# GpSimd makes the low part of the second weight tile behind each norm; its loads of the modulation units are written out

### Which function is being tuned?

```python
def first_block(x, c, ...):
    for l in range(2):
        mod = (silu(c) @ ada_w[l] + ada_b[l])          # 9 vectors of 1024: shift, scale, gate of 3 sublayers
        x = residual_add(x, swiglu(modulate(x, ...)), ...)
        x = residual_add(x, token_mixer(modulate(x, ...)), ...)
        x = residual_add(x, swiglu(modulate(x, ...)), ...)

def modulate(x, g_pre, shift, scale):
    return rms_norm(x, g_pre) * (1 + scale) + shift

def residual_add(x, y, g_post, gate, res_w):
    return x + res_w * (1 + gate) * rms_norm(y, g_post)

def second_block(x, ...):                              # plain: x = x + mixer(rmsnorm(x)); x = x + swiglu(rmsnorm(x))
```

### Which lines change?

Three things. (1) At the end of `sublayer_begin` VectorE no longer makes the low part of tile N+1, except in front of the very first sublayer; it waits for `lo_ready` instead. (2) GpSimd makes that low part in the nine other places, with the same subtraction over the whole tile, as soon as the high part of the tile is there (`hi_ready`) and the low part of the tile in front (`lo_ready`). (3) So that these nine can stand at their places in GpSimd's program, the loop over the unit loads is written out: the same 126 loads with the same waits, 32 up to the first norm, 18 in the mixer, 22 in the second feed-forward layer, and so on.

```diff
@@ sublayer_begin (VectorE)
-                split_low()
+                if T.n["lo_ready"] == 1:
+                    split_low()
+                else:
+                    T.n["hi_ready"] += 1
+                    v.wait_ge(*T.next("lo_ready"))
@@ block.gpsimd
-            with g.Fori(0, (ADA_UNITS - 16) // 2 - 1) as turn:
...
-            g.wait_ge(sems["block1_over"], 1)
-            for l in range(DEPTH):
-                if l:
-                    g.wait_ge(sems["mix_done"], l)
+            issued = [0]
+
+            def units(used):
+                for n in range(issued[0], min(used, ADA_UNITS - 18)):
+                    g.wait_ge(sems["ada_used"], n + 1)
+                    g.dma_start(adat[:, n % 2, :], ada[18 + n]).then_inc(sems[f"ada_full{n % 2}"], 16)
+                issued[0] = used
+
+            def second_low(tile):
+
+                slot = tile % RING
+                g.wait_ge(sems["hi_ready"], tile + 1)
+                g.wait_ge(sems["lo_ready"], tile)
+                g.tensor_tensor(wlo[:, slot, :], raw[:, slot, :], whi[:, slot, :].bitcast(F32), ALU.subtract)\
+                    .then_inc(sems["lo_ready"], 1)
...
+            for layer in range(DEPTH):
+                for used, at in ((32, FFN_TILES), (50, FFN_TILES + MIX1_TILES), (72, B1_TILES)):
+                    units(72 * layer + used)
+                    if (layer, used) == (DEPTH - 1, 72):
+                        g.wait_ge(sems["block1_over"], 1)
+                        block2_load(0)
+                        causal(0)
+                    second_low(layer * B1_TILES + at + 1)
+            for layer in range(DEPTH):
+                at = DEPTH * B1_TILES + layer * B2_TILES
+                g.wait_ge(sems["mix_done"], layer + 1)
+                if layer < DEPTH - 1:
+                    block2_load(layer + 1)
+                    second_low(at + MIX2_TILES + 1)
+                    causal(layer + 1)
+                    second_low(at + B2_TILES + 1)
+                else:
+                    g.dma_start(final_row, final_in.partition_broadcast(P)).then_inc(s_fnorm, 16)
+                    second_low(at + MIX2_TILES + 1)
```

More of the change, by code:

```diff
@@ L2419, in _, with block2_load, causal @@
             g.dma_start(blk[:, 0:N_BLOCK1], block1_in[:, 0:N_BLOCK1]).then_inc(s_blk1, 16)
-            with g.Fori(0, (ADA_UNITS - 16) // 2 - 1) as turn:
[L2421 to L2424, removed]
-            g.wait_ge(sems["block1_over"], 1)
-            for l in range(DEPTH):
-                if l:
-                    g.wait_ge(sems["mix_done"], l)
+            issued = [0]
[10 more added lines that the diff above has]
+                    .then_inc(sems["lo_ready"], 1)
+            def block2_load(l):
                 g.dma_start(blk[:, 0:N_BLOCK2], block2_in[l]).then_inc(s_blk2, 16)
+            def causal(l):
                 g.wait_ge(s_blk2, 16 * (l + 1))
@@ L2434, in _ @@
                                 channel_multiplier=-1).then_inc(sems["wt_ready"], 1)
-            g.wait_ge(sems["mix_done"], DEPTH)
-            g.dma_start(final_row, final_in.partition_broadcast(P)).then_inc(s_fnorm, 16)
+            for layer in range(DEPTH):
[17 more added lines that the diff above has]
+                    second_low(at + MIX2_TILES + 1)
 PI2 = (6.28125, 2029.0 / 2 ** 20, 2 * math.pi - 6.28125 - 2029.0 / 2 ** 20)
```

### What did one profiled run look like?

One profiled execution on the slowest core, in us unless ns is written; L12 is line 12 of the kernel. 1 busy time (PEld: TensorE's weight loads), 2 busy tenths in 40 slices (PEclk: granted clock), 3 DMA queues, 4 the chain that ended last, 5 costly groups with the idle time before them and its releaser, 6 DMA issues.

```text
span 2304.6 us, 38375 instructions
## 1 busy us (share of the span) xinstructions
PE 2242.3 (97%) x14760; PEld 2007.8 (87%) x14760; DVE 1632.8 (71%) x2331; ACT 1234.9 (54%) x1729; POOL 75.0 (3%) x143
## 2 busy tenths in 40 slices
PE   3999999999999999999999999999999999999999
PEld 2888999988888888999988889899888898898888
DVE  7888777678778887677685667666756676667655
ACT  4444567564446446585554465656544555565443
POOL 0100000000000100000000000000000000000000
PEclk9999999999999999999999999999999999999999
DMA  8887465547666875655555546334555463344552
GB/s 321 298 290 270 166 226 178 199 159 282 253 239 218 284 282 187 221 189 215 192 202 198 182 160 207 147 128 166 195 186 183 150 240 140 137 165 176 190 187 104
DMA packets 79509, 467.32 MB, mean 203 GB/s; under 512 B 10080, under 2 KB 10800, under 8 KB 33168
## 3 DMA queue, kind: packets, MB, share of 16 engines
q1 hardware_dynamic: 58480, 389.12, 47.2%
q0 software_dynamic: 19312, 71.74, 8.8%
q10 hardware_dynamic: 1584, 4.62, 0.5%
HBM read 458.56 MB, written 1.05 MB: 199 GB/s over the span
## 4 chain that ended last, share of the span: by engine, by line
PE 88%; ACT 4%; DVE 4%; issue 1%; DMA 1%; ACTq 1%; DVEq 1%
PE ps L811 21%; PE ps L526 17%; PE ps L528 16%; PE ps L527 16%; PE ps L813 10%; DVE wlo L1716 2%; PE ps L640 2%; DMA adat<-in_ada 1%; PE ps L654 1%; PE ps L687 1%; ACT merged L1270 1%; DVE hx L1820 1%; ACT whi L1156 1%; PE ps L606 0%; PE ps L596 0%
## 5 line engine op out<-in xcount | busy, mean ns | idle before, releaser
L1716 DVE TENSOR_TENSOR wlo<-raw,whi 128x2048 fp32r<-128x2048 f32 x360 | 823.7, 2291 | 208.9 <-ACT whi L1156 195.2
L1156 ACT ACTIVATE whi<-raw 128x2048 fp32r<-128x2048 f32 x359 | 686.2, 1913 | 223.5 <-PE ps L528 219.4
L811 PE MATMUL ps<-hx,whi 128*128 128x512 f32 x2112 | 749.8, 399 | 5.3 <-DVE hx L1820 3.7
L813 PE MATMUL ps<-hx,wlo 128*128 128x256 f32 x2112 | 593.4, 281 | 0.0
L811 PEld LDWEIGHTS ps<-hx,whi 128*128 128x128 f32 x2112 | 397.7, 188 | 105.2 <-issue 4.7
L526 PE MATMUL ps<-hx,whi 128*128 128x256 f32 (+1 forms) x1424 | 410.8, 288 | 1.1 <-DVE wlo L1716 1.1
L527 PE MATMUL ps<-hx,whi 128*128 128x256 f32 (+1 forms) x1424 | 402.6, 283 | 0.0
L528 PE MATMUL ps<-hx,wlo 128*128 128x256 f32 (+1 forms) x1424 | 402.6, 283 | 0.0
L813 PEld LDWEIGHTS ps<-hx,wlo 128*128 128x128 f32 x2112 | 399.7, 189 | 2.1
L526 PEld LDWEIGHTS ps<-hx,whi 128*128 128x128 f32 (+1 forms) x1424 | 272.1, 191 | 7.8 <-issue 4.8
L527 PEld LDWEIGHTS ps<-hx,whi 128*128 128x128 f32 (+1 forms) x1424 | 272.4, 191 | 0.2
(11 more groups left out here) (276 smaller groups left out, 2944.5 us busy)
## 6 DMA issues: line engine op xcount, KB each, us to landing
raw<-in_w SPq DMA_DIRECT2D x360, 1024.0 KB, 4.9
adat<-in_ada POOLq DMA_DIRECT2D x128, 512.0 KB, 4.7
raw<-in_ada SPq DMA_DIRECT2D x4, 512.0 KB, 8.3
blk<-in_block POOLq DMA_DIRECT2D x2, 926.5 KB, 5.4
set_a<-set_b SPq DMA_DIRECT2D x24, 64.0 KB
x<-in_x POOLq DMA_DIRECT2D x1, 1024.0 KB, 10.2
raw<-in_ada ACTq DMA_DIRECT2D x2, 512.0 KB, 14.3
set_b<-in_ada SPq DMA_DIRECT2D x2, 512.0 KB, 12.6
```

Source lines behind the costliest of these rows:

```text
L811: mm(ps[:, bank + i, :].rearrange("p (a s) -> p a s", a=2), whi[:, slot, col:col + P], hx[:, :, k, :], start=(k == 0), stop=False)
L813: last = mm(ps[:, bank + i, 0:S], wlo[:, slot, col:col + P], hhi[:, k, :], start=False, stop=(k == KD - 1))
L1156: A(whi[:, slot, :], raw[:, slot, :], ACT.Copy).then_inc(*T.counts("hi_ready"))
L1716: tt(wlo[:, slot, :], raw[:, slot, :], whi[:, slot, :].bitcast(F32), ALU.subtract)\
```

### How fast was the old version?

| | us |
|---|---|
| median of three runs | 2306.53 |
| the profiled execution, its own time | 2306.26 |
| its span, first to last instruction | 2304.6 |
| TensorE busy in the span | 2242.3 (97%) |
| VectorE busy | 1632.8 (71%) |
| ScalarE busy | 1234.9 (54%) |
| GpSimd busy (143 instructions, 75.0 us) | 3% |

### What was predicted before the run?

TensorE, busy 97% of the span, was taken to bound the kernel. Norm delays less the gain, 3.0 + 4.0 + 0.8 - 2.4 = +5.4 us, on 2306.26 gave 2311.7 us; range 2303.5 to 2317.5.

### What happened to the run time?

New time over old: 1.0023, so close to no change.

The changed kernel takes 2311.32 us (median of ten runs, 2309.99 to 2313.49) against 2306.4 for the kernel before (median of ten, one of which took 5648.3): a ratio of 1.0023, 95% interval 1.0014 to 1.0032. It is slower by 4.9 us; the forecast was 2311.7. Its profiled execution took 2310.41 us around a span of 2308.7, against 2306.26 and 2304.6: 4.1 us longer.

The account below looks back on a forecast made before the run.

Parts of the forecast that it names:

- the exclusion: At the norms, GpSimd's subtraction and VectorE's two-SBUF-input instructions exclude each other; the later waits for the other's end, less about 0.15 us.
- the hold: VectorE held up by GpSimd's subtraction at eight norms, delaying them by 3.0 + 4.0 + 0.8 us in all.
- the relief: Nine subtractions of 2.29 us leave VectorE, so TensorE's waits for low parts behind norms go: 2.4 us gained.
- Rival 1: At the norms, no exclusion that matters: only the waits go, 2303.9 us, not slower; chance 0.15.
- Length and start: GpSimd's subtraction takes 4.5 us, between 3.2 and 6.4, and starts 0.29 us behind the high part of tile N+1.
- The delay per norm: 0.74 us behind each gated feed-forward layer, 2.01 behind each gated mixer, 0.8 for both plain mixer norms, nothing at the last.
- the wait it causes: VectorE's low part behind the eighth slice is worth TensorE's wait, not its length: 2.0 us, upper bound 2.6.
- five rows: Five TensorE waits where tile N+1 begins behind a norm: 0.33 us twice, 0.42 twice, 0.5 once; 2.0 us.
- waits nowhere: For the two low parts after the first of three behind the eighth slice, TensorE was said not to wait.
- Rival 2: Behind the two gated mixers TensorE's clock falls before the transposes, 2 us each, giving 2315.7 us; chance 0.13.
- Rivals 3 and 4: GpSimd's subtraction slower than 5.3 us (2328.6 at 6.4), chance 0.08; GpSimd reaching the low part only when VectorE would (2326), 0.02.

Follow-up runs that it names:

- experiment 6: Changed kernel with VectorE making the low part once more itself after GpSimd's subtraction, and more fillers in the gated norms: 2312.74 us, ratio 1.0027 to the kernel before.
- experiment 2: Changed kernel with GpSimd's nine subtractions kept, but VectorE waits for them and makes the low part again itself: 2316.12 us, ratio 1.004 to the kernel before.
- experiment 4: Changed kernel with more fillers before the transposes of gated norms (42 and 52 in place of 28): 2307.3 us, ratio 1.0003 to the kernel before.
- experiment 3: Changed kernel with two GpSimd memsets in place of each subtraction, VectorE then making the low part: 2306.46 us, ratio 0.9999 to the kernel before.
- experiment 5: Kernel before, no GpSimd subtraction, with 12 in place of 28 fillers before the transposes of the six gated norms: 2311.75 us, ratio 1.0023.
- experiment 7: Changed kernel with GpSimd's subtraction split into four instructions of 512 columns: 2311.69 us, ratio 1.0025 to the kernel before.

### Why was the prediction right, and where it was not?

The time came out 0.4 us from the forecast, and that is luck: the exclusion and its place were right, but three errors cancel. Its sum had two terms, +7.8 for the hold and -2.4 for the relief; measured there are three: about +6.2 (experiment 6), -4.8 to -5.4 (experiments 2, 6), and the clock, +3.4 to +4.0 (experiments 4, 6). They add up to +4.8; the runs show +4.9.

- **Exclusion: shown.** It was read from two affine_selects and held in every norm, with 0.20 us of deduction at line 1770 and 0.15 at the squares, where I took 0.15 for all. Rival 1, no exclusion, is out; experiment 3 separates reading from being busy.
- **Length and start.** 4.60 us against 4.5, so the choice between 3.2 and 6.4 was good. The 4497 ns of the Trainium skill (GPSIMD Engine Reference, section 3.1) are a little short here. It starts 0.08 us behind the high part, not 0.29: the row used for that was a DMA issue. The errors offset, and the holds of line 1770, 1.34 and 3.10, came out as forecast, 1.50 and 3.27, but for 0.17.
- **The delay per norm: 1.8 us too high in all.** 0.46, 1.66 and 0.53 or 0.29 against 0.74, 2.01 and 0.38. The 0.53 holds a reading of mine that was wrong: the affine_select does not stand tens of us from the subtractions but directly behind one of them. Part is the shorter hold, part TensorE's slack: the last eight transposes, which it had waited 0.76 for, now follow the first without a wait, and 0.86 of the 1.32 us by which the first came later is swallowed.
- **The relief: the term that was mis-sized, by half.** The step was to take it as "the wait it causes", 2.0 to 2.6 us from five rows. But the waits recorded there were not all that VectorE's low part cost. Measured from start to start each of the five is worth 0.5 to 0.7, not 0.33 to 0.5. And where TensorE "waits nowhere" for the next tile there was something: in both mixers of the second block VectorE's short work for the factor `lam` stood behind the 2.28 us, and behind that ScalarE's exponential (line 1552), the next high part and its low part. Before, TensorE waited for it at tile N+2 (timelines of before, TensorE and ScalarE, then ScalarE in after):

```profile
1368.89 0.39 PE L526 MATMUL ps<-hx,whi 128*128 128x256 f32 x1 [0.21 <-DVE wlo L1716]
```

```profile
1363.08 0.20 ACT L1552 ACTIVATE lam<-lam 128x2 f32<-128x2 f32 x1 [3.73 <-DVE lam L2247]
```

```profile
1365.52 0.20 ACT L1552 ACTIVATE lam<-lam 128x2 f32<-128x2 f32 x1 [1.53 <-DVE lam L2251]
```

  ScalarE now waits 1.53 us for it, not 3.73, and TensorE's wait at tile N+2 is gone. The recorded waits don't show all of the rest: each of the five of 0.33 to 0.5 is worth 0.1 to 0.3 more from start to start, and why is only in part known (the longer first product).

- **The clock: a rival that came true beside the forecast.** Rival 2 had the place right, the transposes behind a mixer, and the half pace of 1.2 GHz; both mixers paid it in the profiled execution, at some 1.3 us each where I took 2. But it happened behind one feed-forward layer too, behind 2.18 us of waiting, where the other three with the same 2.18 kept 2.4 GHz. Experiments 4 and 5 show that the stretch without a product brings the fall, as the rival had it. Treating it as another case, with 0.13, instead of a term of the sum was the second error; it hid the first.
- **Rivals 3 and 4** didn't occur: 4.60 us, begun at once in all nine norms.

Open is what decides between norms with the same stretch without a product. In the profiled executions the clock fell behind 2.18 us in one norm of four (after) and two of four (experiment 2), behind 2.40 in two of four and behind 2.63 in none of two (experiment 7), behind 2.79 in six of six (experiment 5) and behind 3.38 in all four (after, experiment 2); behind 0.50 (experiment 4) in none. So the length of the stretch alone does not decide it. The spread of after goes with the falls: the mean clocks of its ten runs lie from 0.995 (2313.49 us) to 0.998 (2309.99).

### What carries over to other kernels?

Before an instruction that reads SBUF goes to GpSimd, look for VectorE's two-SBUF-input instructions in the time it will run (4.6 us here): the one that meets it pays what is left of it, and if it lies on the critical path, half the work or none is better; look first for idle time on VectorE itself, which here took half the tile for nothing. What an instruction costs in a queue is not the wait it is named for in the table of waits: follow the work behind it on its engine to the next tiles, and compare starts. A delay before products is paid twice if the clock falls meanwhile; the fillers that cover it have to grow with it, or a change is judged by the clock and not by itself.

### What the hardware did that I had not expected

- GpSimd's memsets of 128 x 2048 (1.81 us) don't hold a two-input VectorE instruction at all; its subtraction of the same tile holds it for 3.10 us.
- Four subtractions of 512 columns take 5.06 us where nothing holds them, against 4.60 for one of 2048 and 2.39 for one of 1024. With VectorE in between they take 5.50 or 5.94, so the hold goes both ways.
- The affine_select held even a multiplication of VectorE with one tile as its input: line 1791, 0.37 us longer with 0.56 left.
- TensorE fell to half pace behind 2.18 us of waiting (once in after, twice in experiment 2) and behind 2.79 us (experiment 5), not only behind the 3.38 us of the mixers; behind 2.63 us (experiment 7) it kept its pace twice.
